# Feed-forward weights in three products of rounded parts, and modulation sums from small block buffers of their own

### What is the reference?

```python
D_MODEL = 1024
FFN_HIDDEN = ((-(-(8 * D_MODEL) // 3) + 255) // 256) * 256     # 2816
...
        x = x + _cross(_rmsnorm(x, norm_cross[l]), _rmsnorm(mem, norm_mem[l]),
                       w_cq[l], w_ckv[l], w_co[l])
        h = _rmsnorm(x, norm_ffn[l])
        gate, up = jnp.split(h @ w_gu[l], 2, axis=-1)
        x = x + (jax.nn.silu(gate) * up) @ w_down[l]
    return _rmsnorm(x, final_norm)
...
    c_act = jax.nn.silu(c)
    for l in range(DEPTH_2):
        mod = (c_act @ ada_w[l] + ada_b[l]).reshape(B, 6, D)[:, :, None, :]
        sh1, sc1, g1, sh2, sc2, g2 = (mod[:, i] for i in range(6))
        h = rmsnorm(x, norm_mix[l]) * (1 + sc1) + sh1
        ...
        x = x + g1 * y
        h = rmsnorm(x, norm_ffn[l]) * (1 + sc2) + sh2
        x = x + g2 * peer(h, peer_w_q[l], peer_sub_keys[l], peer_u[l], peer_v[l])
```

### What does the change do?

The chunks `ada` leave the ring. The modulation weight comes in 96 blocks of 0.5 MB, into three buffers of their own (seven from block 64 on), fetched by the same SyncE program behind the chunks named in BLOCKS_BEHIND, each after the block that was in its buffer is read. All chunks `gu` and `down` are split into a rounded high part (ScalarE) and a low part (VectorE), the normed activations and the feed-forward's hidden activations too, and TensorE takes three products for each former one. The sums are moved in VectorE's program: they stand between the stages as shown. Left out of the diff below are the places of the buffers and the packing of the inputs.

```diff
--- before.py
+++ after.py
@@ -73,13 +73,9 @@
 
 
 def _plan():
-    ada = [("ada", l, j) for l in range(2) for j in range(12)]
-    order = [("win", i) for i in range(5)] + [("mla",), ("ck",), ("cv",)]
-    for name in [("wo", 0), ("wo", 1), ("wcq",), ("wco",)] + [("gu", i) for i in range(FT // 2)] + [("down", i) for i in range(6)]:
-        order += [name, ada.pop(0)]
-    for name in [("ev", 0), ("ev", 1), ("ev", 2)]:
-        order += [name, ada.pop(0)]
-    order += [("evs",), ("evo", 0), ("evo", 1)] + [("pq", 0, i) for i in range(4)]
+    order = [("win", i) for i in range(5)] + [("mla",), ("ck",), ("cv",), ("wo", 0), ("wo", 1), ("wcq",), ("wco",)]
+    order += [("gu", i) for i in range(FT // 2)] + [("down", i) for i in range(6)]
+    order += [("ev", 0), ("ev", 1), ("ev", 2), ("evs",), ("evo", 0), ("evo", 1)] + [("pq", 0, i) for i in range(4)]
     order += [("od", i) for i in range(6)] + [("odo", 0), ("odo", 1)] + [("pq", 1, i) for i in range(4)]
     return order
 
@@ -87,7 +83,17 @@
 STREAM = _plan()
 WIN = (0, 416, 928, 1188, 1700, 1956)
 
-IN_PARTS = [("od", i) for i in range(1, 6)]
+IN_PARTS = [("gu", i) for i in range(FT // 2)] + [("down", i) for i in range(6)] + [("od", i) for i in range(1, 6)]
+
+
+
+ADA_BLOCKS = 96
+BLOCKS_BEHIND = {("wcq",): 3, ("gu", 0): 6, ("gu", 1): 5, ("ev", 0): 4, ("ev", 1): 3, ("pool",): 11, ("evs",): 7, ("evo", 1): 11}
+BLOCKS_BEHIND |= {name: 3 for name in [("gu", i) for i in range(3, 11)] + [("down", 0), ("down", 1)]}
+BLOCKS_BEHIND |= {("down", i): 4 for i in range(2, 6)}
+BLOCKS_A = 64
+BUFFER = [b % 3 if b < BLOCKS_A else (b - BLOCKS_A) % 7 for b in range(ADA_BLOCKS)]
+assert sum(BLOCKS_BEHIND.values()) == ADA_BLOCKS
 SIZE = {("mla",): 2 * 384 + 768, ("evs",): 1024, ("down", 5): 2048}
 SIZE |= {("win", i): KT * (WIN[i + 1] - WIN[i]) for i in range(5)}
 
...
@@ -456,13 +470,26 @@
                     mm = pe.matmul(out_, p, q, start=(first and i == 0), stop=(last and i == 2))
                 return mm
 
-            def parts(name):
-
-                pe.wait_ge(sem("ht_parts"), 1)
+            def parts(name, nk=KT):
+
                 pe.wait_ge(sem("weights_low"), split_no[name] + 1)
-                return r3(weights_high(name), KT), r3(weights_low(name), KT)
+                return r3(weights_high(name), nk), r3(weights_low(name), nk)
+
+            def turned_in_parts(name, ht_ready=None):
+
+                w = parts(name)
+                for i in range(2):
+                    t = claim((name, i))
+                    for j in range(2):
+                        for k in range(KT):
+                            if ht_ready is not None and i == j == k % 2 == 0:
+                                pe.wait_ge(sem("ht_parts"), ht_ready + k // 2 + 1)
+                            c = slice(i * 256 + j * P, i * 256 + (j + 1) * P)
+                            mm = in_parts(t[:, j * T:(j + 1) * T], [p[:, k, c] for p in w], [h[:, k, :] for h in ht_parts], k == 0, k == KT - 1)
+                    released[name] = publish(mm, (name, i))
 
             def rows_in_parts(name):
+                pe.wait_ge(sem("ht_parts"), 8)
                 w = parts(name)
                 for b in range(NB):
                     t = claim((name, b))
@@ -616,24 +643,20 @@
                                        start=(k == 0), stop=(k == 3))
                     released[("wco",)] = publish(mm, ("wco", b, half))
             turn("ffn")
-            pe.wait_ge(sem("h_ready"), H_READY["ffn"])
             for i in range(FT // 2):
-                name = ("gu", i)
-                wait_weights(pe, name)
-                turned(name, name, HT, r3(weights(name), KT), 512)
-            pe.wait_ge(sem("act_ready"), FT // 2)
+                turned_in_parts(("gu", i), ht_ready=0 if i == 0 else None)
             down = [claim(("down", b, half)) for b in range(NB) for half in range(2)]
             for c in range(6):
                 name = ("down", c)
-                wait_weights(pe, name)
                 nk = 4 if c < 5 else 2
-                w = r3(weights(name), nk)
+                w = parts(name, nk)
+                pe.wait_ge(sem("act_ready"), (4 * c + nk) // 2)
                 for k in range(nk):
                     kt = 4 * c + k
                     for b in range(NB):
                         for half in range(2):
-                            mm = pe.matmul(down[2 * b + half], act_t[:, kt, b * P:(b + 1) * P], w[:, k, half * 512:(half + 1) * 512],
-                                           start=(kt == 0), stop=(kt == FT - 1))
+                            mm = in_parts(down[2 * b + half], [a[:, kt, b * P:(b + 1) * P] for a in (act_high, act_low)],
+                                          [p[:, k, half * 512:(half + 1) * 512] for p in w], kt == 0, kt == FT - 1)
                             if kt == FT - 1:
                                 released[name] = publish(mm, ("down", b, half))
                 if c < 5:
@@ -939,12 +962,13 @@
             for b in range(NB):
                 put(cross_v[:, b, :], ("cv", b))
             stored("cv")
-            act.wait_ge(sem("c_loaded"), 16)
-            act.activation(c_row, c_row, ACT.Silu).then_inc(sem("c_row"), 1)
             attention(ATT["self"])
             act.wait_ge(sem("y_ready"), 1)
             root("y")
             root("cross", "wo")
+            act.wait_ge(sem("c_loaded"), 16)
+            act.activation(c_row, c_row, ACT.Silu).then_inc(sem("c_row"), 1)
+            high_part(("gu", 0))
             for i in range(2):
                 put(cross_q[:, 2 * i:2 * i + 2].rearrange("p a t -> p (a t)"), ("wcq", i))
             stored("wcq")
@@ -954,6 +978,7 @@
                 i = tile_no[("cross_t", b, 0)]
                 act.wait_ge(sem(f"drained{i % 8}"), i // 8 + 1)
                 act.sem_inc(sem("heads_turned"), 1)
+            high_part(("gu", 1))
             root("ffn", "wco")
             for i in range(FT // 2):
                 if i >= 2:
@@ -962,6 +987,9 @@
                 t = tile_no[(("gu", i), 0)]
                 act.wait_ge(sem(f"drained{t % 8}"), t // 8 + 1)
                 act.sem_inc(sem("silu"), 1)
+                high_part(IN_PARTS[i + 2])
+            for c in range(2, 6):
+                high_part(("down", c))
             root("end1", "down")
 
             def experts(l):
@@ -1147,9 +1175,16 @@
 
             def split_ht():
 
-                step(dve.tensor_copy(ht_parts[0], HT))
-                settle()
-                dve.tensor_tensor(ht_parts[1], HT, ht_parts[0].bitcast(F32), ALU.subtract).then_inc(sem("ht_parts"), 1)
+                quarter = [slice(2 * q, 2 * q + 2) for q in range(4)]
+                step(dve.tensor_copy(ht_parts[0][:, quarter[0]], HT[:, quarter[0]]))
+                for q in range(4):
+                    if q < 3:
+                        step(dve.tensor_copy(ht_parts[0][:, quarter[q + 1]], HT[:, quarter[q + 1]]))
+                        settle(1)
+                    else:
+                        settle()
+                    k = quarter[q]
+                    dve.tensor_tensor(ht_parts[1][:, k], HT[:, k], ht_parts[0][:, k].bitcast(F32), ALU.subtract).then_inc(sem("ht_parts"), 1)
 
             def low_part(name):
 
@@ -1236,25 +1271,24 @@
                 wait_own_tile(("o", units[-1]["no"]))
                 settle()
 
-            ada_left = [(l, j) for l in range(2) for j in range(12)]
-
-            def modulation():
-
-                l, j = ada_left.pop(0)
-                i = 12 * l + j
-                name = ("ada", l, j)
-                if i == 0:
-                    dve.wait_ge(sem("c_row"), 1)
-                wait_weights(dve, name)
-                w = r3(weights(name), 4)
-                at_ = 48 * l + 4 * j
-                for n in range(4):
-                    step(dve.tensor_tensor_reduce(out=w[:, n], in0=w[:, n], in1=c_row, scale=1.0, scalar=0.0, op0=ALU.mult, op1=ALU.add,
-                                                  accum_out=MOD[:, at_ + n:at_ + n + 1]))
-                settle()
-                dve.sem_inc(sem("ada_summed"), 1)
-                released[name] = (sem("ada_summed"), i + 1)
-                step(dve.tensor_tensor(MOD[:, at_:at_ + 4], MOD[:, at_:at_ + 4], col("ada_b", at_, 4), ALU.add))
+            ada_done = [0]
+
+            def modulation(n):
+
+                for b in range(ada_done[0], ada_done[0] + n):
+                    dve.wait_ge(sem(f"ada_block{BUFFER[b]}_arrived"), 16 * (BUFFER[:b].count(BUFFER[b]) + 1))
+                    if b == 0:
+                        dve.wait_ge(sem("c_row"), 1)
+                    x = ada_block[BUFFER[b]]
+                    dve.tensor_tensor_reduce(out=x, in0=x, in1=c_row, scale=1.0, scalar=0.0, op0=ALU.mult, op1=ALU.add,
+                                             accum_out=MOD[:, b:b + 1]).then_inc(sem("ada_block_read"), 1)
+                ada_done[0] += n
+
+            def add_ada_bias(l):
+
+                dve.wait_ge(sem("ada_block_read"), (48, ADA_BLOCKS)[l])
```

(80 more changed lines are left out.)

### Where does the old version spend its time?

The page is one execution under the profiler, slowest core; times in us unless marked ns, Lnnn a source line. Parts: engine busy times, 40 slices in busy tenths (PEclk is TensorE's granted clock), DMA queues, the critical chain, the costliest instruction groups (busy, mean ns, idle before and its releaser), DMA issues.

```text
span 2645.9 us, 36558 instructions
## 1 busy us (share of the span) xinstructions
PE 2441.4 (92%) x13322; PEld 2048.7 (77%) x13322; DVE 1843.7 (70%) x4026; ACT 432.4 (16%) x880; POOL 177.4 (7%) x132
## 2 busy tenths in 40 slices
PE   8887999887999999999999976689999999999997
PEld 6655786354789789999999955558887999999997
DVE  2234334353979878888888854559898788888887
ACT  2321100011123320000000033411333000000001
POOL 0000000000028100000000000000670000000000
PEclk9988999988999999999999988899999999999999
DMA  5404577743241455555555543023215555555553
GB/s 209 155 5 187 215 294 290 311 168 145 82 132 51 141 178 190 183 183 189 190 185 182 180 184 124 1 96 116 91 47 194 175 184 189 190 186 183 187 190 119
DMA packets 87353, 429.93 MB, mean 162 GB/s; under 512 B 10080, under 2 KB 10720, under 8 KB 77152
## 3 DMA queue, kind: packets, MB, share of 16 engines
q1 hardware_dynamic: 87264, 428.75, 45.8%
HBM read 427.66 MB, written 1.05 MB: 162 GB/s over the span
## 4 chain that ended last, share of the span: by engine, by line
PE 78%; DVE 15%; DMA 3%; ACT 2%; issue 1%; DVEq 0%; ACTq 0%; PEldq 0%
PE ps L456 50%; PE ps L488 10%; PE ps L478 6%; DVE HN L1485 4%; PE ps L672 4%; DVE HN L1483 3%; PE ps L635 3%; DMA ring<-in_stream 2%; DVE ring L1252 2%; PE ps L518 1%; PE ps L536 1%; DVE HT L1139 1%; PE ps L659 1%; ACT arena L882 1%; DVE arena L1495 1%
## 5 line engine op out<-in xcount | busy, mean ns | idle before, releaser
L456 PE MATMUL ps<-ring_rounded,HN_rounded 128*128 128x512 f32 x3072 | 742.0, 392 | 7.4 <-DVE ring_rounded L1503 4.2
L456 PEld LDWEIGHTS ps<-ring_rounded,HN_rounded 128*128 128x128 f32 x3072 | 560.9, 188 | 125.8 <-issue 14.7
L456 PE MATMUL ps<-ring_rounded 128*128 128x256 f32 x3264 | 619.4, 283 | 0.0
L1503 DVE TENSOR_TENSOR ring_rounded<-ring,ring_rounded 128x1024 fp32r<-128x1024 f32 x460 | 561.6, 1222 | 19.5 <-ACT ring_rounded L1004 12.3
L456 PEld LDWEIGHTS ps<-ring_rounded 128*128 128x128 f32 x3264 | 522.3, 191 | 7.9
L456 PE MATMUL ps<-HT_rounded,ring_rounded 128*128 128x256 f32 x1632 | 461.8, 283 | 0.0
L1499 DVE CAST ring_rounded<-ring 128x1024 fp32r<-128x1024 f32 x406 | 279.9, 689 | 164.8 <-DMA ring<-in_experts_u 163.8
L488 PE MATMUL ps<-HT,ring 128*128 128x256 f32 x1472 | 332.5, 387 | 20.9 <-DVEq L1146 17.6
L488 PEld LDWEIGHTS ps<-HT,ring 128*128 128x128 f32 x1472 | 284.0, 195 | 64.7 <-DVEq L1146 19.3
L456 PEld LDWEIGHTS ps<-HT_rounded,ring_rounded 128*128 128x128 f32 x1632 | 312.5, 191 | 7.9
L1767 POOL TENSOR_SCALAR HN<-iota,slots_t 128x128 f32<-128x128 f32 x128 | 177.2, 1388 | 1795.0 <-DVEq L1475 1759.7
(11 more groups left out here) (204 smaller groups left out, 1776.3 us busy)
## 6 DMA issues: line engine op xcount, KB each, us to landing
ring<-in_stream SPq DMA_DIRECT2D x69, 2048.0 KB, 8.3
ring<-in_experts_u SPq DMA_DIRECT2D x256, 512.0 KB, 4.4
ring<-in_experts_v SPq DMA_DIRECT2D x256, 512.0 KB, 3.6
ring<-in_stream SPq DMA_DIRECT2D x2, 1024.0 KB, 7.6
arena<-in_keys SPq DMA_DIRECT2D x2, 1024.0 KB, 14.1
ring<-in_stream SPq DMA_DIRECT2D x1, 1664.0 KB, 8.1
ring<-in_stream SPq DMA_DIRECT2D x1, 1040.0 KB, 19.0
X<-in_x SPq DMA_DIRECT2D x1, 1024.0 KB, 4.8
```

The source lines that it names most:

```text
L456: mm = pe.matmul(out_, p, q, start=(first and i == 0), stop=(last and i == 2))
L1503: return dve.tensor_tensor(dst, src, h.bitcast(F32), ALU.subtract)
```

### How fast was the old version?

| what | value |
|---|---|
| median of 3 runs | 2654.74 us (2654.43 to 2656.48) |
| profiled execution | 2647.65 us, span 2645.9 us |
| busy: PE, PEld, DVE, ACT | 92%, 77%, 70%, 16% |
| gate and up: first product to the first of down | 281.43 to 441.74 us |
| down: first product to last | 441.74 to 517.5 us |
| in 289 to 442 us: DVE busy, moved | 56.40 us, 276 GB/s |
| in 442 to 517.5 us: DVE busy, moved | 28.53 us, 290 GB/s |
| sums of the last chunk `ada` beside down end; X is added | 523.91 us |
| HT for `wcq`: transposes end, first scaling starts | 216.1, 219.79 us |

### What did the forecast say?

The prediction took TensorE to bound the feed-forward and summed -30 + 4 - 5 + 3 for waits not foreseen = -28 us, giving 2627 us, 8 in 10 between 2611 and 2641.

### Did it help?

The edit saved 1.5% of the run time.

The kernel after takes 2616.21 us (median of 4 runs, 2612.63 to 2618.28), the kernel before 2655.18 us (2654.43 to 2656.48) beside it. The ratio is 0.9851 with a 95% interval of 0.9834 to 0.9868: 39 us faster.

A forecast was written before the change was run, and what follows sets the result against it.

The forecast's parts named there:

- waits not foreseen: Whole kernel: an allowance of 3 us added to the forecast time.
- Products: Feed-forward on TensorE: three rounded products take 0.35 us for 256 columns and 0.69 us for 512.
- Gate and up: Feed-forward's first stage: eleven chunks at 11.4 us need 126 us, the activations' split about 3 us; 30 us gained.
- Down and its tail: Feed-forward's last stage: held loads cost TensorE about 15 us; it lasts as long as before, its tail about 3 us longer.
- The sums ahead of attention: Ahead of cross attention sums no longer hold up HT: 3.6 us gained, perhaps 2 more before self attention, 1 lost after.
- The term before self attention: Sums moved from ahead of self attention: perhaps 2 us more gained.
- Between `wcq` and gate and up: Ahead of the feed-forward: 1 us lost after the attention gains, and about 3 us for the activations' split.
- The even mix: Even block's mix: it waits as before, and its added sums find VectorE idle.

### Why was the prediction right, and where it was not?

The forecast was 2627 us within 2611 to 2641, 28 us faster. Measured were 2616.21 us, 39 us faster: direction and range held, and 11 us of the gain were missed.

**The main cause.** It is not the rounded products but where and how the modulation weight is summed. With the float32 feed-forward put back and the blocks kept, the kernel took 2625.7 us, so 29.5 of the 39 us came without a single rounded product, and the products added 9.5 us. About half of the 29.5 us is the place of the first two groups of sums alone: moved in the kernel before together with the silu that the first one needs, and with nothing else changed, they gave 2640.32 us, 15 us less (10 to 19 by the interval of the ratio). The other half is that the ring no longer carries that weight, read from the stages of these two kernels. The ring's sums and loads had cut into gate and up (159.5 us with the sums moved, 153.9 us with blocks), and the last chunk had come late after down (TensorE waited 15.09 us there before, 6.48 us with blocks). The share of the products depends on what stands beside them: with a fourth block buffer in down the kernel in rounded products took 2595.63 us, 30 us less than the float32 one with three buffers. They could give so little here because down gave most of their gain back.

**The sum.** Added up from its own terms it is looser than it looks. Gate and up at 160.3 us before, 126 us after and 3 us of split are 31.3 us gained. With 3 us lost in the tail of down, 5.6 gained at the sums and 1 lost after them that is 32.9 us, and 29.9 less the 3 us set aside for waits not foreseen. The terms were entered as 30, 4 and 5, which gives 28: about 2 of the missed 11 us are this rounding. Also 32 products of 0.35 us are 11.2 us a chunk, where 11.4 was used (which is what was measured), and 3.62 and 4.42 us of rounding and subtraction are 8.0 us, not 8.3.

**Products.** It was said that three rounded products take 0.35 us at 256 columns and 0.69 us at 512 where float32 takes 0.43 and 0.86. The trace after has 0.36 and 0.69. The Trainium skill, "FP8 and Floating Point Precision", section "TensorE Precision Notes", counts a true float32 product as four passes (H*H + H*L + L*H + L*L). Leaving out the last would be three quarters, an estimate of 0.32 and 0.65 us; the trace has somewhat more.

**Gate and up.** About 126 us for eleven chunks were forecast, and 127.1 us measured. The 30 us gained there, split included, was also about right, since the stage lost 33.2 us and began 4.2 us later than without the split. But the step put all of it down to the products. Against float32 with blocks the products saved 26.8 us, and 5.6 to 6.4 us were waits on the ring. VectorE kept up, as said: one chunk's work of about 10 us in a period of 11.43 us.

**Down and its tail.** It was said that the fourth block of a chunk must wait for a buffer, that the next chunk's load stands behind it in SyncE's order, that rounding, subtraction and load then follow one another in some 18 us where the products last 11, at a cost of about 15 us, and that down would last as long as before with a tail 3 us longer. It happened so, but for the tail: the loads were issued 19.2 and 17.8 us apart, and down took 74.8 us instead of 75.8 where it takes 60.6 us without the hold. Of these 14.2 us 10.0 were waits of TensorE and 4.2 products at the lower clock behind them, a term that the forecast did not name. The wait behind down grew from 15.09 to 20.81 us, by 5.7 us and not 3. The experiments show the cause. A fourth buffer, with the same sums and bytes, took the kernel to 2595.63 us, and three blocks per chunk to 2591.83 us. So this one hold costs 20 to 24 us. The products' 26.8 us were gained in gate and up, and about 17 us of them given back through the split at the start, down and the wait after it.

**The sums ahead of attention: the step that failed.** The forecast had 3.6 us for HT of the cross attention (the normed and turned activations that its query products wait for), "perhaps 2 more before self attention", and 1 lost after. The term before self attention was the one mis-sized. With the sums moved in the kernel before, the stretch from the cross values (the last products ahead of self attention) to the first query product was 11.2 us shorter: 6.3 us up to the turning of the cross attention's input, where 2 had been set down, and 4.9 us behind it, where 3.6 had. What was missed is that the silu and its table load stood there too, so that the first maximum of the scores came 6.8 us later and TensorE stood idle for 9.27 us instead of 2.42. In the kernel after the stretch was 14.5 us shorter (116.5 to 102.0 us), and 2.7 us of it are the clock, in the turning of the first scores and the 40 products behind it. Before, the granted clock fell during the long idle time; it was 0.53, 0.50 and 0.69 in the three 4 us from 114 to 126 us, the lower of its two levels of 1.2 and 2.4 GHz for most of that time. The Trainium skill, "TensorE: Matmul & The Clock Gate", section "What's actually happening", names 1.2 GHz as the clock of an idle array. The trace agrees with its 0.50. The 40 products of scores that follow took 12.0 us before and 10.2 after. But this part is in part chance: the kernel with three blocks per chunk of down, whose code up to there is that of the kernel after, needed 106.7 us for the stretch and 12.3 for the 40 products, and with the sums moved alone they took 11.9.

**Between `wcq` and gate and up.** `wcq` holds the weights of the query products. 1 us for the sums and 3 us for the split had been set down as lost behind it. It was 4.6 us, in order.

**The even mix.** It was said to find VectorE idle for its added sums. It did: 75.0 us before and 74.8 us after between the first products behind down, the closing norm's, and those that spread the gain g1 of the even block, and still 74.8 us with five sums more.

**Waits not foreseen.** 3 us had been set aside for them. The longer tail of down used 2.7 us of them, and they were more than made up for ahead of `wcq`, where 12.0 us were gained and 5.6 forecast.

### What carries over to other kernels?

Before a group of background work is priced by its length, look at what lies ready behind it: here two groups of four sums, 5 us each, one of them with a silu and ahead of an attention, cost 15 us where 6 had been put down, most of it because TensorE waited for all of that work. Follow a single in-order queue of loads name by name: one fetch that waits for a buffer holds every load behind it, and the gain of a faster stage is then paid back in the next one. When two changes come together, put one of them back alone. The faster products were the visible half of this change and a quarter of its gain; with the hold in down gone they are worth about 30 us, so a share found this way holds for the kernel it was measured in.

### What did the runs show of the hardware that was not expected?

A much shorter idle time than 9 us can already end at the lower clock, and it need not. Where self attention's first scores are turned, TensorE was idle for 2.42 us in the kernel after, in the kernel before with its first sums moved, and in the one with three blocks per chunk of down. In the kernel after the clock stayed at 1.00 and the 40 products that follow took 10.20 us. With the sums moved it was 0.61 from 114 to 118 us, and they took 11.88 us. With three blocks per chunk, where the code up to there is that of the kernel after, it was already 0.50 from 112 to 116 us. The window of the kernel before with the sums moved:

```profile
114.00:118.00 4.00, 4.00 (x11) 2.52 (x11) 0.00 (x0) 1.28 (x4) 0.00 (x0) 0.61 0.00 0
```

and of the one with three blocks per chunk:

```profile
112.00:116.00 4.00, 3.99 (x12) 2.91 (x13) 0.30 (x1) 3.04 (x10) 0.00 (x0) 0.50 0.96 397
```

So a stage with short gaps differs by a few microseconds between profiled executions although its code is the same, as the odd block's attention also did (68.1 to 72.1 us in seven kernels), and two profiled executions say little about gains of that size.

The loads moved 338 GB/s over the whole down stage with a fourth buffer (DMA share 0.91), and 401 GB/s over 4 us of the kernel after. 231 GB/s, as down had with three buffers, is far from a bound.
